# Four key tiles in one pass over the features, and two kinds of column sums as high and low parts

### What is the reference?

```python
def rms_norm(x, g):
    xf = x.astype(jnp.float32)
    y = xf * lax.rsqrt(jnp.mean(xf * xf, axis=-1, keepdims=True) + EPS)
    return (y * g.astype(jnp.float32)).astype(x.dtype)
...
    h = rms_norm(x, g_mix_pre)                       # x: 1024 positions x 1024 features
    a, u, v, q, k, vv, gates = jnp.split(h @ w_in, IN_SPLITS, axis=-1)   # k, vv: 512 columns each
    yc = attend(q, k, vv, sb_bias).reshape(B, T, SB_WIDTH)
```

### What was edited?

The four key tiles are made together, slice by slice. The splits of the first value slices move between those of the last key slices, on GpSimd and VectorE. The square sums and the sample's row sums are split into a high part (ScalarE) and a low part (VectorE), and each sum over the partitions is two fp32r products with a matrix of minus ones instead of one f32 product with ones; the sign is turned back by ScalarE's scale. The warm-up at the start has 19 products instead of 10.

```diff
 # GpSimd
-            for n in range(len(SPLIT) * KT):
-                p, k = SPLIT[n // KT], n % KT
+            for p, k in SPLITS:
                 if p == W_K:
                     pool.wait_ge(kw_in[k], 16)
+                elif k == KT - 1:
+                    pool.wait_ge(k1_ps, PAIRS)
                 else:
                     if k == 0:
                         pool.wait_ge(*panel_in(p))
                     pool.wait_ge(kw_used, k + 1)
 # ScalarE
+            act.wait_ge(sum_made, KT - 1)
+            act.wait_ge(xlo_made, KT + 1)
+            A(sq_hi[:, :], sq_sum[:, :], ACT.Copy).then_inc(sqhi_made, 1)
             act.wait_ge(k1_ps, 1)
             A(*key_tile(0), ACT.Copy).then_inc(k_first, 1)
...
-                A(rs_key[:, c * CH:(c + 1) * CH], bank(c)[:, 0:CH], ACT.Ln, bias=eps[:, :], scale=1.0 / D).then_inc(ln_made, 1)
+                A(rs_key[:, c * CH:(c + 1) * CH], bank(c)[:, 0:CH], ACT.Ln, bias=eps[:, :], scale=-1.0 / D).then_inc(ln_made, 1)
...
+                if n == 4:
+                    for i, (row, made) in enumerate(((k_sum, k_sum_made), (v_sum, v_sum_made))):
+                        act.wait_ge(made, KT)
+                        A(row_hi[i][:, :], row[:, :], ACT.Copy).then_inc(rowhi_made, 1)
 # VectorE, in the loop over slices and behind it
+                if k in (5, 6):
+                    weights_left(W_VV, k - 5)
...
+            dve.wait_ge(sqhi_made, 1)
+            V.tensor_tensor(sq_lo[:, :], sq_sum[:, :], sq_hi[:, :].bitcast(F32), ALU.subtract).then_inc(sqlo_made, 1)
+            for k in range(2, KT - 1):
+                weights_left(W_VV, k)
             dve.wait_ge(k1_ps, 2)
             V.tensor_copy(*key_tile(1)).then_inc(k_raw, 1)
-            for k in range(4):
-                weights_left(KT + k)
             dve.wait_ge(rs_made, 1)
+            dve.wait_ge(k1_ps, 3)
             V.tensor_tensor(*key_tile(2), rs2, ALU.mult).then_inc(k_left, 1)
-            weights_left(KT + 4)
+            weights_left(W_VV, KT - 1)
+            dve.wait_ge(k1_ps, PAIRS)
+            V.tensor_tensor(*key_tile(3), rs2, ALU.mult).then_inc(k_left, 1)
...
+            for i, row in enumerate((k_sum, v_sum)):
+                dve.wait_ge(rowhi_made, i + 1)
+                V.tensor_tensor(row_lo[i][:, :], row[:, :], row_hi[i][:, :].bitcast(F32), ALU.subtract).then_inc(rowlo_made, 1)
 # TensorE
             for k in range(1, KT - 1):
                 pe.wait_ge(xhi_made, k + 2)
-                pe.wait_ge(whi_made, k + 1)
-                for ct in range(3):
+                pe.wait_ge(whi_made, split_upto(W_K, k))
+                for ct in range(PAIRS):
                     key_products(ct, k, 0)
...
-            for ct in range(3):
+            for ct in range(PAIRS):
                 for n in range(3):
                     t = key_products(ct, KT - 1, n)
                 t.then_inc(k1_ps, 1)
-            for k in range(KT):
-                for n in range(3):
-                    t = key_products(3, k, n)
-                t.then_inc(kw_used, 1)
-                for c in ((0, 1), (2,))[k - 1] if 1 <= k < 3 else ():
-                    pe.wait_ge(sum_made, KT - 1)
+                for c in ((), (0, 1), (2,), ())[ct]:
+                    pe.wait_ge(sqlo_made, 1)
                     if c == 2:
                         pe.wait_ge(k_raw, 1)
                     else:
                         pe.wait_ge(k_first, 1)
-                    M(bank(c)[:, 0:CH], ones[:, :], sq_sum[:, c * CH:(c + 1) * CH], start=True, stop=True).then_inc(ss_key, 1)
+                    for part in (sq_hi, sq_lo):
+                        t = M(bank(c)[:, 0:CH], neg_ones[:, :], part[:, c * CH:(c + 1) * CH], start=(part is sq_hi), stop=(part is sq_lo))
+                    t.then_inc(ss_key, 1)
...
-            for n, (row, made) in enumerate(((k_sum, k_sum_made), (v_sum, v_sum_made))):
-                pe.wait_ge(made, KT)
+            for n in range(2):
+                pe.wait_ge(rowlo_made, n + 1)
                 pe.wait_ge(v_left, ROW_BANKS[n] + 1)
-                M(bank(ROW_BANKS[n])[0:1, :], ones[:, 0:1], row[:, :], start=True, stop=True).then_inc(v_ps, 1)
+                for part in (row_hi[n], row_lo[n]):
+                    t = M(bank(ROW_BANKS[n])[0:1, :], neg_ones[:, 0:1], part[:, :], start=(part is row_hi[n]), stop=(part is row_lo[n]))
+                t.then_inc(v_ps, 1)
...
-WARM_START, WARM_NORM = 10, 10
+WARM_START, WARM_NORM = 19, 10
...
+SPLITS = [(W_K, k) for k in range(6)] + [(W_VV, 0), (W_K, 6), (W_VV, 1), (W_K, 7)] + [(W_VV, k) for k in range(2, KT)]
+def split_upto(p, k):
+    return SPLITS.index((p, k)) + 1
```

More of the change, by code:

```diff
@@ L69 @@
 W_K, W_VV, W_SG, W_A, W_Q, W_U, W_G = range(7)
-SPLIT = (W_K, W_VV)
 W_BR = W_G + 6
@@ L170, in build @@
         rs_str = sb("rs_str", [P, NQ])
+        s_ss = ExitStack()
+        sq_lo = sb("sq_lo", [P, TK], F32R, s_ss)
+        s_ss.close()
+        s_row = ExitStack()
+        row_hi = [sb(f"row_hi{i}", [P, BW], F32R, s_row) for i in range(2)]
+        s_row.close()
         rs_key = sb("rs_key", [P, TK])
         rs_tok = sb("rs_tok", [P, NT])
+        s_sh = ExitStack()
+        sq_hi = sb("sq_hi", [P, TK], F32R, s_sh)
+        s_sh.close()
         h = sb("h", [P, KT, NH])
@@ L189, in build @@
         x_prev = v_tok[:, NT - 2:NT, :].rearrange("p n c -> p (n c)")
+        s_rl = ExitStack()
+        row_lo = [sb(f"row_lo{i}", [P, BW], F32R, s_rl) for i in range(2)]
+        s_rl.close()
         k_sum, v_sum = (sb(n, [P, BW]) for n in ("k_sum", "v_sum"))
@@ L256, in build @@
         page_in = [sem(f"page_in{i}") for i in range(2 * NPG)]
-        (params_in, pick_zero, pick_made, rows_zero, bias_hi, bias_lo, carry_raw, carry_hi, carry_lo, x_late, k_first, k_sum_made, sel_made, before_in, before_ps, before_made, vsg_made, pages_in, v_sum_made, k_raw, sq_added, stream_in, id_in, consts, masks, sq_made,
+        (params_in, sqhi_made, sqlo_made, rowhi_made, rowlo_made, pick_zero, pick_made, rows_zero, bias_hi, bias_lo, carry_raw, carry_hi, carry_lo, x_late, k_first, k_sum_made, sel_made, before_in, before_ps, before_made, vsg_made, pages_in, v_sum_made, k_raw, sq_added, stream_in, id_in, consts, masks, sq_made,
          ln_made, rs_made, k_left, v_ps, v_left, q_ps, q_made, qcol_made, bias_made, rows_made, z_ps, zb_made, abs_made,
@@ L264, in build @@
          sphi_made, splo_made, kv_stored, conv_stored, y_made) = (sem(n) for n in (
-            "params_in", "pick_zero", "pick_made", "rows_zero", "bias_hi", "bias_lo", "carry_raw", "carry_hi", "carry_lo", "x_late", "k_first", "k_sum_made", "sel_made", "before_in", "before_ps", "before_made", "vsg_made", "pages_in", "v_sum_made", "k_raw", "sq_added", "stream_in", "id_in",
+            "params_in", "sqhi_made", "sqlo_made", "rowhi_made", "rowlo_made", "pick_zero", "pick_made", "rows_zero", "bias_hi", "bias_lo", "carry_raw", "carry_hi", "carry_lo", "x_late", "k_first", "k_sum_made", "sel_made", "before_in", "before_ps", "before_made", "vsg_made", "pages_in", "v_sum_made", "k_raw", "sq_added", "stream_in", "id_in",
             "consts", "masks", "sq_made", "ln_made", "rs_made", "k_left", "v_ps", "v_left", "q_ps", "q_made", "qcol_made",
@@ L498, in _ @@
                 else:
-                    A((k_smp, v_smp)[n - NT], bank(ROW_BANKS[n - NT])[0:1, :], ACT.Copy).then_inc(v_left, 1)
+                    A((k_smp, v_smp)[n - NT], bank(ROW_BANKS[n - NT])[0:1, :], ACT.Copy, scale=-1.0).then_inc(v_left, 1)
             act.dma_start(a_ext[:, :, AX - 1 - PB:AX - 1], pool_state).then_inc(state_in, 16)
@@ L597, in _, with weights_left @@
             dve.wait_ge(id_in, 16)
[L599 to L602, removed]
+            def weights_left(p, k):
+                dve.wait_ge(whi_made, split_upto(p, k))
+                V.tensor_tensor(w_lo[:, k, :], panel(p, KT)[:, k, :], w_hi[:, k, :].bitcast(F32), ALU.subtract
                                 ).then_inc(wlo_made, 1)
@@ L610, in _ @@
                     if part.start == 0:
-                        weights_left(k)
+                        weights_left(W_K, k)
                 dve.wait_ge(sq_made, k + 1)
@@ L630, in _ @@
                 V.tensor_tensor(dst, dst, rs2, ALU.mult).then_inc(k_left, 1)
[L631 to L634, removed]
             dve.wait_ge(masks, 1)
@@ L884, in _ @@
                 pe.wait_ge(xhi_made, c + 1)
-                for ct in range(3):
+                for ct in range(PAIRS):
                     key_products(ct, 0, 0, (c,))
                 pe.wait_ge(xlo_made, c + 1)
-                for ct in range(3):
+                for ct in range(PAIRS):
                     key_products(ct, 0, 1, (c,))
                 pe.wait_ge(wlo_made, 1)
-                for ct in range(3):
-                    key_products(ct, 0, 2, (c,))
+                for ct in range(PAIRS):
+                    t = key_products(ct, 0, 2, (c,))
+            t.then_inc(kw_used, 1)
             for k in range(1, KT - 1):
                 pe.wait_ge(xhi_made, k + 2)
```

(21 more changed lines are left out.)

### Where does the old version spend its time?

One profiled execution on the slowest core, in us unless ns is written; L12 is line 12 of the kernel. 1 busy time (PEld: TensorE's weight loads), 2 busy tenths in 40 slices (PEclk: granted clock), 3 DMA queues, 4 the chain that ended last, 5 costly groups with the idle time before them and its releaser, 6 DMA issues.

```text
span 387.9 us, 6867 instructions; the slowest of 8 cores (385.9 to 387.9 us)
## 1 busy us (share of the span) xinstructions
PE 377.7 (97%) x2886; PEld 347.1 (89%) x2886; DVE 195.5 (50%) x429; ACT 121.6 (31%) x227; POOL 59.6 (15%) x102
## 2 busy tenths in 40 slices
PE   7999999999999999999999999999999999999993
PEld 6888788888799998988899999989999999999992
DVE  2894289900118568778675534231755556530003
ACT  3760211011123344534563540025433223330000
POOL 4240151000131111135521000013000000000000
PEclk9999999999999999999999999999999999999999
DMA  5789310580272319999666399995988986668801
GB/s 178 279 326 305 122 57 27 166 269 0 91 266 81 138 29 321 320 174 235 236 216 218 91 180 271 323 331 179 290 294 291 286 302 210 244 202 303 292 2 55
DMA packets 11758, 79.50 MB, mean 205 GB/s; under 512 B 2592, under 2 KB 3744, under 8 KB 7248
## 3 DMA queue, kind: packets, MB, share of 16 engines
q1 hardware_dynamic: 7776, 74.74, 58.8%
q10 hardware_dynamic: 3296, 2.56, 3.7%
q0 software_dynamic: 656, 1.76, 1.2%
HBM read 77.82 MB, written 1.24 MB: 204 GB/s over the span
## 4 chain that ended last, share of the span: by engine, by line
PE 77%; issue 13%; POOL 3%; DVE 2%; ACT 1%; DMA 1%; SPq 0%; POOLq 0%; DVEq 0%; ACTq 0%
PE ps L1158 21%; PE ps L949 14%; PE ps L878 12%; PE ps L933 12%; PE ps L1174 10%; PE ps L1140 4%; POOL soft_hi L421 2%; DMA ring<-w_key 1%; PE ps L1048 1%; PE ps L1020 1%; PE ps L1038 1%; DVE sub L798 1%; PE ps L946 0%; PE ps L920 0%; PE ps L940 0%
## 5 line engine op out<-in xcount | busy, mean ns | idle before, releaser
L1158 PE MATMUL ps<-h,ring 128*128 128x131 f32 x704 | 80.2, 275 | 0.3 <-ACT h L568 0.3
L1158 PEld LDWEIGHTS ps<-h,ring 128*128 128x128 f32 x704 | 79.8, 189 | 0.7 <-issue 0.5
L949 PE MATMUL ps<-h,ring 128*128 128x131 f32 (+2 forms) x640 | 79.8, 280 | 0.0
L949 PEld LDWEIGHTS ps<-h,ring 128*128 128x128 f32 x640 | 74.7, 189 | 4.7 <-issue 3.0
L1174 PE MATMUL ps<-g_t,ring 128*128 128x129 f32 x352 | 39.5, 274 | 0.0
L1174 PEld LDWEIGHTS ps<-g_t,ring 128*128 128x128 f32 x352 | 39.4, 191 | 0.0
L580 ACT ACTIVATE conv<-up_x,conv_p 128x131 f32<-128x131 f32 x44 | 19.5, 489 | 47.9 <-DVE up_x L829 47.9
L839 DVE SCALAR_TENSOR_TENSOR conv<-up_x,conv_p,conv 128x131 f32<-128x131 f32 x88 | 27.4, 353 | 13.9 <-ACT conv L580 13.2
L421 POOL TENSOR_SCALAR soft_hi<-soft 128x520 fp32r<-128x520 f32 x16 | 15.0, 937 | 80.0 <-DVE soft L751 80.0
L523 ACT ACTIVATE soft<-zb 128x520 f32<-128x520 f32 x16 | 10.2, 638 | 51.8 <-DVE zb L711 51.8
L933 PE MATMUL ps<-w_lo,x_hi 128*128 128x512 f32 x64 | 25.3, 396 | 0.0
(11 more groups left out here) (178 smaller groups left out, 531.9 us busy)
## 6 DMA issues: line engine op xcount, KB each, us to landing
ring<-w_in SPq DMA_DIRECT2D x11, 2048.0 KB, 15.3
ring<-w_up SPq DMA_DIRECT2D x11, 2048.0 KB, 9.6
ring<-w_dn SPq DMA_DIRECT2D x8, 1408.0 KB, 7.7
ring<-w_br SPq DMA_DIRECT2D x3, 2048.0 KB, 9.1
ring<-w_out SPq DMA_DIRECT2D x2, 2048.0 KB, 12.6
x_raw<-x_keys SPq DMA_DIRECT2D x7, 513.0 KB, 9.3
ring<-w_key SPq DMA_DIRECT2D x8, 256.0 KB, 9.8
x_str<-x_keys ACTq DMA_DIRECT2D x1, 524.0 KB, 13.8
```

What stands on the lines that cost most here:

```text
L949: t = M(out, w[:, k, ct * P:(ct + 1) * P], x[:, k, cols], start=(k == 0), stop=(k == count - 1))
L1158: t = M(tiles(UP_BANKS[n % 4], 2, NQ)[:, i, :], panel(p, KT)[:, k, (2 * (n % 2) + i) * P:(2 * (n % 2) + i + 1) * P], h2[:, k, :], start=(k ...
```

### How fast was the old version?

| what | before |
|---|---|
| time, median of 3 runs | 391.65 us (390.76 to 391.93) |
| the profiled execution | 389.61 us |
| its span on the slowest core (core 6) | 387.9 us (385.9 to 387.9 over the cores) |
| TensorE busy with products | 377.7 us, 97% |
| VectorE / ScalarE / GpSimd busy | 50% / 31% / 15% |
| first key product, first value product | 7.02 us, 55.23 us |
| first value panel | issued at 19.88 us, landed 15.3 us later |
| VectorE, one slice in the key stage | x low part 1.28, weight low part 0.68, square sum 1.22 us |

### What was predicted before the run?

The prediction took TensorE as the limit around the change; 0.6 us from the square sums plus 0.9 us from the row sums made 1.5 us off 391.65, about 390.1 us, range 389.0 to 391.6.

### Did it help?

Faster: a run takes 0.74% less time than it did.

| | before | after |
|---|---|---|
| time in the first comparison, median | 391.93 us (390.76 to 393.45) | 388.98 us (387.95 to 389.27) |
| time after, as a ratio of the time before | | 0.9926, 95% interval 0.9907 to 0.9945 |
| the profiled execution / its slowest core's span | 389.61 / 387.9 us | 389.15 / 387.4 us |
| first key product, over the cores | 6.6 to 7.8 us | 7.1 to 8.3 us |
| first value product, over the cores | 53.3 to 55.2 us | 54.2 to 55.5 us |

The change is 0.7% faster in this comparison. The two profiled executions differ by only 0.5 us: the one of before was faster than all the timed runs of before.

The account below looks back on a forecast made before the run.

Parts of the forecast that it names:

- The sums: Square sums of the keys and row sums on TensorE, as one-pass products: 0.6 us and 0.9 us saved.
- For the slowest core I book nothing: Nine added warm-up products at TensorE's start: slow core gains a little, others lose some; nothing counted for the slowest core.
- I count it done at 51 to 52: VectorE's copy of key tile 1, wanted at about 52 us, predicted done at 51 to 52: thin but enough.
- The value panel: First value data, split on GpSimd and VectorE: predicted to land at about 35 us.
- its way to the other side: Low-rate warm-up starts keys 2 us later; VectorE delays third square sum 1.5 us; ends at 393.6 us.

### Why the prediction came close, and where it failed

**Outcome.** Forecast were 390.1 us, range 389.0 to 391.6, and faster. Measured were 388.98 us, 0.7% below the kernel before: the direction is right, the time 0.02 us below the lower edge of the range. The main cause is the cheaper sums: with them alone, in the old order and with the old warm-up, the spans of cores 0 to 3 fell by 1.8 us (387.23 to 385.45 on average). The longer warm-up with nothing else changed took 1.15 us off the slowest core (388.59 to 387.44 us). The new order, as the change has it, takes some back, because TensorE has to wait for a copy: 1.1 to 1.2 us on seven of the eight cores in the profile of the change, 0.2 to 1.0 us on cores 0 to 3 in a later profile. In spans, warm-up and sums in the old order gave 386.03 us for the slowest core, the change 387.05; the two were not run in the same comparison, so the 1.0 us between them is less certain than the wait itself.

**The sums: the mechanism and the sizes held.** The forecast was 0.6 us from the square sums and 0.9 from the row sums, from the pace of the one-pass key products, 0.233 us for 512 columns. In the kernel with the sums and the long warm-up in the old order, the square sums went from 1.72 to 0.94 us and the row sums from 1.81 to 0.92, together 1.67 us.

**"For the slowest core I book nothing" for the warm-up: this step failed.** That some cores gain and others lose was seen rightly from two cores of one execution, but the metric is the worst of eight cores in every run. Before, the slowest core was 1.41 us above the mean of the cores (388.59 and 387.18 us, 23 runs); with 19 warm-up products and nothing else it is 0.51 above (387.44 and 386.93). The cost on the five cores that had started at full rate, 0.2 to 1.1 us of later start from the profile of before to that of the change, is smaller than what the unlucky ones lost. The rows show what happened: after 4.3 us of products and 1.2 to 1.6 us of idle time, three of eight cores started their key products 0.43 us apart (512 columns in 0.43 us are 1.2 GHz, the lower of the two levels), and came to the higher level of 2.4 GHz (0.233 us) after 3.6 us of them, at 10.57 us on core 6. The length of the idle time does not tell these three from the other five, which had 1.2 to 2.4 us. With products up to, or nearly up to, the arrival of the data all eight started at 0.233 us. The Trainium skill, "TensorE: Matmul & The Clock Gate", section "What's actually happening", has the half rate as the default, which activity releases; the trace agrees, 0.43 us at first and 0.233 us once products had run.

**The copy of key tile 1, "I count it done at 51 to 52": this step failed too.** TensorE wanted the copy at about 52.5 us on the slowest core and it ended at 53.6. The prediction gives no working for its figure; the rows show three things that hold VectorE up. The value panel landed at 36.2 us on that core, one later than forecast; this alone is not it, since on core 5 GpSimd began the panel's splits at 34.8 us and TensorE waited 1.1 us as well. Then VectorE needed 8.7 us for seven operations (36.96 to 45.68 us) that at the durations of before, 1.28, 0.68 and 1.22 us, make 6.5: those are of a stretch in which GpSimd worked now and then, and the change makes it work without a pause from 36.31 to 45.22 us. The Trainium skill, "SBUF — State Buffer", section "Who interferes with whom", says that a VectorE instruction with two inputs in SBUF contends with a GpSimd instruction that reads SBUF; the trace agrees, 0.68 us alone and 1.09 beside the splits. The trace of before held the longer figure too: on core 6 the low part of x that starts at 17.18 us took 1.64 us, beside a split of GpSimd that ran from 16.10 to 17.74. Last, VectorE waited 1.1 us for ScalarE's high part of the square sums. That the wait on the copy is the cost, and no other thing of the order, was shown by moving the copy ahead of five of the value splits: it ended at 51.7 us, the gap of 1.2 us closed, and the slowest core's span was 385.90 us, the level of the old order with the same sums and warm-up (386.03). The prediction had named this wait, at 1.5 us, in its way to the other side; the other half of that, a warm-up that runs on at the low rate and starts the keys 2 us later, came in part: the keys began 0.2 to 1.4 us later over the cores.

**The sum came near because two errors cancel, which is luck.** 0.6 + 0.9 less nothing is 1.5 us. Booked at nothing were the warm-up, worth 1.15 us on the slowest core, and the wait for the copy, up to 1.2 us the other way. With 1.67 us for the sums, the parts make about 1.6 us as an estimate (1.67 + 1.15 - 1.2). Where the change and the kernel before were run beside each other once more, it was worth 1.65 us on the slowest of cores 0 to 3. Behind a slow start the wait for the copy shrinks, which hides part of the warm-up's worth: the change with 10 warm-up products again had a slowest core at 387.52 us, 0.5 above the change itself, though in another comparison.

**What stays open.** In the runs in which the forecast was measured the change gained 2.9 us, twice what was forecast. There the kernel before took 391.9 us, in the later runs 390.2. Spans of the single cores are not on record for those runs of before; that their starts were worse is possible, but not shown. What the order costs by itself in a time was not measured in one comparison either.

### What carries over to other kernels?

Where the metric is the worst of several cores, size a start-up effect by the spread of the cores over many runs, not by one core: keeping TensorE busy until the first data arrive delayed good cores by up to 1.1 us and still took 1.1 us off the time. When an order lets an engine work ahead, recount its durations with its neighbour working too (1.09 us here for 0.68), and place what another engine waits for (here one copy out of PSUM) ahead of what only must be ready later. A sum over partitions in f32 on a busy TensorE took half the time with a high and a low part (0.92 us for 1.81), where two engines off the critical path make the parts; once they are on it, as ScalarE and VectorE were here ahead of the third square sum, the making of the parts counts too.

### What did the runs show of the hardware?

The granted clock in the profile's rows is 1.00 over the stretch from 6 to 10 us on core 6 before, in which the products start 0.43 us apart, and 1.00 where they start 0.233 us apart; there the level is read from the distance of the starts. On core 4 of the run with the sums alone, whose first key products ran at full rate, the column does show the fall: 0.50 between 9 and 11 us, with products 0.43 us apart. GpSimd and VectorE beside each other: a subtraction of two 128x512 tiles in SBUF took 0.68 us alone and 1.09 us beside GpSimd's splits, and the low part of x, 128x1026, 1.28 and 1.63 us. A split of GpSimd took 0.62 us alone and 1.1 us in that stretch (eight in 8.91 us).
